# A mixture-of-experts tile loop: the down products of the last tile in front of the transposes of the next tile's token rows

**Profiler page.** The page is one execution under the profiler, slowest core; times in us unless marked ns, Lnnn a source line. Parts: engine busy times, 40 slices in busy tenths (PEclk is TensorE's granted clock), DMA queues, the critical chain, the costliest instruction groups (busy, mean ns, idle before and its releaser), DMA issues.

```text
span 1126.8 us, 14285 instructions
## 1 busy us (share of the span) xinstructions
PE 1039.3 (92%) x4838; PEld 556.7 (49%) x4838; DVE 463.1 (41%) x993; ACT 379.2 (34%) x715; POOL 107.8 (10%) x183
## 2 busy tenths in 40 slices
PE   8999999999999989999999889999369989898981
PEld 7745865544556645345546544444264434444440
DVE  2111343435665552343134413332751356454564
ACT  1100332455632235544432201111102346464552
POOL 4100000000000001000000000000001133332342
PEclk9999999999999999999999969999659999899996
DMA  8301532252222221113751352211239988979642
GB/s 254 108 19 43 201 125 84 72 205 75 57 75 75 75 70 32 52 45 36 78 148 57 96 225 75 75 54 49 66 108 381 374 291 306 351 246 350 238 153 76
DMA packets 117958, 154.90 MB, mean 137 GB/s; under 512 B 29035, under 2 KB 91819, under 8 KB 117867
## 3 DMA queue, kind: packets, MB, share of 16 engines
q1 hardware_dynamic: 92778, 103.98, 30.3%
q10 hardware_dynamic: 16224, 29.65, 7.4%
q0 software_dynamic: 8896, 20.47, 5.2%
HBM read 136.32 MB, written 49.58 MB: 165 GB/s over the span
## 4 chain that ended last, share of the span: by engine, by line
PE 67%; DMA 11%; DVE 6%; issue 5%; ACT 4%; SPq 3%; POOL 1%; ACTq 1%; DVEq 0%; POOLq 0%
PE psum_all L1536 20%; PE psum_all L2059 11%; PE psum_all L1652 8%; PE psum_all L1607 5%; DMA arena<-slot_rows,partner_now 4%; PE psum_all L1683 3%; PE psum_all L1717 3%; DMA arena<-x_scratch,tok_now 3%; DMA slot_rows<-arena 2%; PE psum_all L2151 2%; PE psum_all L1741 2%; PE psum_all L1680 2%; PE psum_all L1709 1%; SPq L819 1%; SPq L822 1%
## 5 line engine op out<-in xcount | busy, mean ns | idle before, releaser
L1536 PE MATMUL psum_all<-arena 128*128 128x512 f32 (+7 forms) x800 | 232.5, 462 | 0.0
L1536 PEld LDWEIGHTS psum_all<-arena 128*128 128x128 f32 (+1 forms) x800 | 129.5, 180 | 89.3 <-issue 63.2
L2059 PE MATMUL psum_all<-arena 128*128 128x512 f32 (+1 forms) x288 | 121.1, 603 | 0.2 <-DMA arena<-in_w_out 0.2
L2151 PE MATMUL psum_all<-arena 128*128 128x512 f32 (+1 forms) x256 | 114.5, 601 | 1.2 <-ACT arena L1440 0.8
L1192 ACT ACTIVATE psum_all<-psum_all,neg_max 128x128 f32<-128x128 f32 (+7 forms) x96 | 65.7, 684 | 104.9 <-DVE neg_max L2323 104.6
L1652 PE MATMUL psum_all<-arena 128*128 128x384 f32 (+1 forms) x288 | 92.5, 474 | 0.0
L2059 PEld LDWEIGHTS psum_all<-arena 128*128 128x128 f32 (+1 forms) x288 | 51.2, 188 | 64.0 <-issue 63.3
L2151 PEld LDWEIGHTS psum_all<-arena 128*128 128x128 f32 x256 | 48.0, 193 | 56.8 <-issue 56.6
L1652 PEld LDWEIGHTS psum_all<-arena 128*128 128x128 f32 x288 | 53.2, 190 | 35.9 <-issue 6.5
L2168 PE MATMUL psum_all<-arena 128*128 128x512 f32 (+1 forms) x128 | 62.9, 638 | 3.3 <-ACT arena L1481 3.3
L2323 DVE TENSOR_REDUCE neg_max<-psum_all 128x1 f32<-128x128 f32 (+7 forms) x96 | 65.1, 719 | 1.6
(11 more groups left out here) (441 smaller groups left out, 1352.4 us busy)
## 6 DMA issues: line engine op xcount, KB each, us to landing
slot_rows<-slot_rows ACTq DMA_DIRECT2D x9, 2048.0 KB, 8.9
arena<-in_w_exp_gate SPq DMA_DIRECT2D x16, 1024.0 KB, 12.0
arena<-in_w_exp_up SPq DMA_DIRECT2D x16, 1024.0 KB, 13.8
arena<-in_w_exp_down SPq DMA_DIRECT2D x16, 1024.0 KB, 11.1
slot_rows<-arena ACTq DMA_DIRECT2D x19, 512.0 KB, 6.7
arena<-in_x_prompt SPq DMA_DIRECT2D x16, 512.0 KB, 4.3
arena<-in_w_in SPq DMA_DIRECT2D x2, 2048.0 KB, 10.9
arena<-in_cache_nsa_kv SPq DMA_DIRECT2D x64, 64.0 KB, 1.9
```

What stands on the lines that cost most here:

```text
L1536: ins = nc.tensor.matmul(row_bank(j)[p0:p0 + n, 0:cn], xT[:, k, tok0(t):tok0(t) + n], wv[:, k, c0:c0 + cn], start=(k == 0), stop=(k == KD ...
L2059: ins = nc.tensor.matmul(psum[2 * (t % 2) + i][p0:p0 + n, :], lhs, wo[:, k, i * 512:(i + 1) * 512], start=(k == 0), stop=(k == KD - 1), ti ...
L2151: ins = nc.tensor.matmul(psum[0][:], xT_slot[:, k, :], w, start=(k == 0), stop=(k == KD - 1))
```

**Old kernel.**

| What | Value |
|---|---|
| Median of three runs (lowest to highest) | 1129.37 us (1126.7 to 1132.43) |
| The profiled execution, its span | 1128.57 us, 1126.8 us |
| TensorE matmul busy | 1039.3 us (92%), 4,838 matmuls |
| VectorE busy | 463.1 us (41%) |
| ScalarE busy | 379.2 us (34%) |
| GpSimd busy | 107.8 us (10%) |
| Mean granted clock of TensorE, share of full | 0.952 |
| Transposes of the token rows (L2123) | 168, that is 21 turns of 8 |
| First turn of token rows, last down products (L2168) | begin at 841.29 us and 1097.07 us |

**Computes.**

```python
def moe(x, w_router, w_gate, w_up, w_down):
    ...
    gate = jnp.einsum('nk,nke->ne', top_w, jax.nn.one_hot(top_i, N_EXPERTS, dtype=f32))
    h = jax.nn.silu(jnp.einsum('nd,edf->nef', xt, w_gate)) * jnp.einsum('nd,edf->nef', xt, w_up)
    y = jnp.einsum('nef,efd->nd', h * gate.astype(h.dtype)[..., None], w_down)
    return y.reshape(shp)
...
x = layer_norm(DEEPNORM_ALPHA * x + moe(x, w_router, w_gate, w_up, w_down), ln_g[1], ln_b[1])
```

**Patch.** In `slot_tile`, on TensorE alone, the call that transposes the next tile's token rows moves behind the down products of the tile before. No work is added or left out, and no other engine's program changes.

```diff
             def slot_tile(t):
                 gate_up(t)
-                turn_slots(t + 1)
                 if isinstance(t, int) and t > 0:
                     down_loaded(t - 1)
                 if not isinstance(t, int) or t > 0:
                     down(t - 1)
+                turn_slots(t + 1)
                 pe.wait_ge(h_ready, t + 1)
                 for f in range(F // P):
                     ins = nc.tensor.transpose(psum[6][:, f * P:(f + 1) * P], h_row[:, f * P:(f + 1) * P], ident[:])
```

**Estimate beforehand.** The prediction took TensorE to run nearly without a gap where the change acts, though not always to set the pace: 13 us of new stalls less 5.5 absorbed by gaps, about 7.5 us more, gave 1137 us, range 1127 to 1147.

**Outcome.** Run time went up by 1.2%.

The changed kernel takes 1141.08 us (1139.94 to 1142.96, four runs) against 1128.21 us before (four runs; the 1129.37 above was the median of the first three): 1.16% more, ratio 1.0116 with a 95% interval of 1.0097 to 1.0136. The profiled execution took 1142.96 us, with a span of 1141.2 us against 1126.8.

A forecast was written before the change was run, and what follows sets the result against it.

The forecast's parts named there:

- The step that 18 tiles lose about 0.72 us each: On TensorE, 18 tiles with down products before a used turn lose the copy's cover: 0.72 us each, together 13 us.
- The step that 5 to 6 us come back: At three or four TensorE gaps from late gathered rows, down products (3.44 us) fill in, taking 5 to 6 us off.
- The way to the other side: Row gathers alone set pace: three filled gaps save 13 us, half the stalls hide, 1123 us; over 0.5% faster: 0.12.

**Why the loss came, and where the prediction stood.**

The main cause is the uncovered copy. The token rows that TensorE transposes (the turn) must be copied from PSUM by VectorE and ScalarE before the next gate and up may start, and the down products used to run meanwhile. With the down products in front, TensorE idles 0.55 us at each tile and starts again a little slower: 12.18 us for a tile against 11.40. With the results stored to a second buffer, so that the partner gathers wait for no store (the other expert's share is then left out of the sum), the new order was still 15.1 us slower (1122.49 against 1107.39), and between the gate and up of tile 1 and of the last tile the loss was 13.57 us over 18 tiles, 0.75 each. With a quarter of the down products put back behind the turn to cover the copy, the idle time was gone and two thirds of the loss came back (1133.32 us); with three quarters behind it, all of it (1128.65 against 1128.62). With the turn moved behind the transposes of h too, so that nothing covers the copy, the idle time rose to 0.77 us and the kernel took 1149.91 us.

- The step that 18 tiles lose about 0.72 us each, 13 us, read from the one tile that had no down products, was right: 0.75 to 0.78 us each, and 12.85 us between those two points of the profiled executions.
- The step that 5 to 6 us come back, because the down products fill the gaps where gathered rows are late, was wrong, and it is the whole miss: 7.5 us were forecast on top of the kernel before and 12.9 measured, and the 5.4 between them are the 5.5 taken off here. The three gaps were 11.4 us before and 11.3 after, and the three tiles that hold them took 53.65 us before and 55.44 after, 1.8 more, where the forecast had them shorter. The down products that were to fill them need h, and ScalarE copies h only behind its next copy into the result buffer, which waits until the partner rows of another tile have been added: in the trace of before h arrived at 973.96 us, 1.2 us ahead of the late rows at 975.15. Both instructions hung on the same late chain, and exchanging them moved the wait from one to the other. The arrival of h could have been read from the trace before the change. That the 13 us without this term come so close to the 12.9 measured is in part chance: 18 tiles at the measured 0.78 us would make 14.0.
- The clock gave nothing back either: the slow transposes and down products behind two of the gaps cost 5.6 us before, the slow down products behind all three (granted clock 0.57 to 0.69) 6.7 us after.
- The way to the other side, that the row gathers set the pace and half of the stalls hide, did not happen. It also counted slow transposes at three gaps, where the trace before has them at two. With the partner gathers waiting for no store the old order gained 21 us and all three gaps were gone, so it was the round from store over partner gather that made them; and there the new order cost 15.1 us, no less than with the gaps in place.
- A later turn does have a price of its own: with the copy covered but the turn 2.6 us late the kernel kept 4.7 us of the loss, and with the turn 0.86 us late none. With all down products in front of the turn and the partner gathers waiting for no store it adds nothing that can be seen: 18 tiles at 0.78 us make 14.0 us, and 13.57 were measured. That its slower tiles give the gathers the time is argued, not shown.

**What to carry to other kernels.**

When an engine's instructions are put into another order, ask of each copy out of PSUM what ran while it was made; the price of losing it can often be read from a tile at the edge of the loop that never had the cover. Before an instruction is counted as filler for a gap, look up in the trace when its own operands arrive, for they may hang on the chain that made the gap. To cover a copy does not take the whole block of work: here a quarter of the down products behind the turn removed the idle time, though 4.7 us of the loss were kept until three quarters stood there. The Trainium skill says in "Perfetto Trace Analysis", section "Matmuls", that independent matmul groups should rotate through PSUM banks so that the copying of one overlaps the matmuls of the next. The trace bears out what the overlap is worth, with 0.55 us idle per tile without it; but the banks are the same in both kernels here, and it was the order that took the overlap away.

**What the runs showed of the hardware that was not expected.**

The same kind of gap on TensorE did not always bring the clock down. With three quarters of the down products in front of the turn, a wait of 3.16 us ahead of the last down products was followed by 3.69 us of them (granted clock 1.00); in the same order with the partner gathers waiting for no store the same wait was followed by 5.39 us (0.68). After 2.92 us in the kernel before, the next instructions ran at granted clock 1.00, and after 2.73 us in the changed one the down products took 5.24 instead of 3.60 us (0.69).
